# Routing half of a tile early, and a gather ring of 4 KB places, in a two-layer encoder on one core

## The chip, the core and the metric

The kernel is one program on one core of a Trainium2 chip. Five engines run their own instruction streams in order: TensorE (PE, with its weight loads PEld), VectorE (DVE), ScalarE (ACT), GpSimd (POOL) and SyncE (SP). They meet on semaphores. Sixteen DMA engines move data between HBM and the on-chip memory for SP and POOL. The metric is device time in microseconds, the median of the runs; smaller is better.

## What is computed

Two request batches of 256 tokens and width 1024 pass through a trunk of two layers with shared weights. A layer adds a mixer (a state-space branch, SSD, beside windowed attention, merged by gates) and then a feed-forward part in which each token picks its experts:

```python
for l in range(DEPTH):
    hn = rms_norm(x, norm1_w[l]);  proj = hn @ w_in[l]
    y_ssd = ssd_branch(...);  y_att = attention_branch(...)
    merged = gates[:, :, 0] * (y_ssd @ w_ssd_out[l]) + gates[:, :, 1] * (y_att @ w_attn_out[l])
    x = x + merged @ w_out[l]
    x = x + peer_ffn(rms_norm(x, norm2_w[l]), w_query[l], sub_keys[l], expert_u[l], expert_v[l])
return rms_norm(x, final_norm_w)

def peer_ffn(xn, w_query, sub_keys, expert_u, expert_v):      # 8 heads, 128 keys a side, top 16
    q = (xt @ w_query).reshape(T, 8, 2, 128)
    s = einsum('thsk,snk->thsn', q, sub_keys)
    sv, si = top_k(s, 16)                                     # per token, head and side
    cand = (sv[:, :, 0, :, None] + sv[:, :, 1, None, :]).reshape(T, 8, 256)
    cv, ci = top_k(cand, 16)
    idx = si0[ci // 16] * 128 + si1[ci % 16];  g = softmax(cv)
    hid = gelu(einsum('td,thkd->thk', xb, expert_u[idx]))     # 128 experts for each token
    return einsum('thk,thkd->td', g * hid, expert_v[idx])
```

## The kernel before

**Passes.** Layer and batch make four passes m = 0 to 3, two tiles of 128 tokens each. A pass runs the stages `norm`, `ssd` (8 groups), `att` (4 pairs of heads), `mrg` (8 columns), `out`, `norm2`, `query` (16 projections and key scores) and `route`. Weights come over SP into a ring of six units.

**Slots.** The feed-forward part of a pass has 256 slots, 128 for each tile: one slot is one of the 8 x 16 choices, for all 128 tokens. For a slot POOL gathers 128 rows of 8 KB (u and v of an expert, 1 MB) by an indirect DMA (L576), DVE takes the dot product of u with the normed token (L1470), ACT makes gelu and weight (L1063, L1068), and the weighted v is added either on TensorE through a diagonal matrix (ACT L1076, two matmuls L871) or on DVE (L1479). The gathers go into a ring of NB = 8 buffers of 8 KB a partition. Gather n waits for the sum of slot n - 8 (`summed`), and POOL asks for it when it comes to slot n - 4 (AHEAD = 4).

**Order.** The slots of pass m - 1 are done during the mixer of pass m; those of the last pass follow it, in a tail. `BESIDE` deals slots to stages (name, first, last, number, percent of sums on TensorE), `deal` turns it into due places, and `together` puts each engine's slot work (`tick`) between its mixer steps at these places. The numbers in `EACH` order the work and make no time. DVE, ACT, PE and POOL each do their stream in order, so a slot whose gather is late holds the mixer work behind it on DVE.

**Routing.** `search` finds the best keys of a head and tile during `query`. `route(n, piece)` then picks the 16 best candidates of the heads of portion n in `PARTS` and makes the row numbers; its last piece releases `i_ok`, which the portion's first gather waits for. `gates` makes the softmax weights. In pass 0 tile 0 is routed as heads 0 to 3 (during `query`, 10 slots follow at once) and heads 4 to 7 (in `route`). In passes 1 to 3 all 8 heads of tile 0 are routed in 10 pieces in `route`, among 20 slots. Tile 1 is routed in ssd groups 0 to 3 of the next pass (`LATE_PIECES`), for the last pass in the tail.

**The normed tokens** `xn2` hold three tiles; both tiles of a pass are written in `norm2` from one broadcast load of the norm's weights (L565).

Of the kernel before, what the change touches and what calls it, by code (L numbers as in the profile page):

```python
# [8 lines left out]
U32 = mybir.dt.uint32  # L9
U16 = mybir.dt.uint16  # L10
ALU = mybir.AluOpType
# [66 lines left out]
NB = 8  # L78
LAG = 3
AHEAD = NB - LAG - 1  # L80
DIAGS = 5

# [13 lines left out]
PARTS = [(0, 0, 0, 4), (0, 0, 4, 8)] + [(m, t, 0, 8) for m in range(PASSES) for t in range(2) if m or t]  # L96
# [3 lines left out]
def part_of(p, k):  # L100
# [6 lines left out]
BESIDE = [("norm", 0, 1, 8, 60), ("ssd", 0, 2, 22, 80), ("ssd", 2, GROUPS, 70, 50), ("att", 0, 4, 65, 15), ("mrg", 0, 8, 42, 5),  # L107
          ("out", 0, 1, 11, 0), ("norm2", 0, 1, 5, 100), ("query", 0, 2 * PH + 1, 13, 0), ("route", 0, REST, 20, 100)]
# [23 lines left out]
LATE_PIECES = [(), (0,), (1,), (2,), (), (3,), (4,), (), (5,), (6,), (7,), (), (8,), (9,), (), ()]  # L132
LATE_STEPS = 4

LAST_ROUTE = 48
FINALS = {64: (0, 0), 68: (0, 1), 140: (1, 0)}
# [111 lines left out]
def build(nc, x_prompt, x_sample, consts, biases, rel, par, w_ssd, w_att, w_mrg, w_out, w_qry, w_uv,  # L248
          w_n2, w_final, y_prompt, y_sample):
    with ExitStack() as ctx:  # L250
# [36 lines left out]
        xn2 = sb("xn2", [P, 3, D])  # L287
        idx = sb("idx", [P, NT, SLOTS_T], U32)
        gate = sb("gate", [P, NT, SLOTS_T])
        hid = sb("hid", [P, SLOTS_P])  # L290
        gelu = sb("gelu", [P, SLOTS_P])
        wgt = sb("wgt", [P, SLOTS_P])
        diag = [sb(f"diag{n}", [P, P]) for n in range(DIAGS)]
        rows = [sb(f"rows{n}", [P, 2 * D]) for n in range(NB)]
        late_keys = sb("late_keys", [P, 4 * SLOTS_T])
        iota16 = sb("iota16", [P, 16], BF16)
# [31 lines left out]
        n2b = cut(D)  # L328
        after_n = used[0]
        first = rows[NB - 1]  # L330
# [68 lines left out]
        room = [routing_room(arena[:, late_room:while_heads]), routing_room(yT[:, 8:16, :].rearrange("p c t -> p (c t)"))]  # L399
        used[0] = while_heads  # L400
        v16x16 = [cut(4 * SLOTS_T), late_keys[:, :]]
        work = [cut(4 * SLOTS_T), late_keys[:, :]]
        v16 = [w[:, 0:2 * SLOTS_T].rearrange("p (h i k) -> p h i k", h=PH, i=2) for w in v16x16]
        x16 = [w[:, 2 * SLOTS_T:].bitcast(U32).rearrange("p (h i k) -> p h i k", h=PH, i=2) for w in v16x16]
        pij = [w.bitcast(U32).rearrange("p (n k) -> p n k", n=4) for w in work]
        pf = [w.rearrange("p (n k) -> p n k", n=4) for w in work]
        idh = [w[:, 0:2 * SLOTS_T].rearrange("p (n k) -> p n k", n=2) for w in work]
        row = [w[:, 2 * SLOTS_T:3 * SLOTS_T] for w in work]
# [37 lines left out]
        out_mm, x_mid, n2_in = count("out_mm", 1), count("x_mid", 2), count("n2_in", 16)  # L446
        q_ev, q_s, q_sv = count("q_ev", 16), count("q_s", PH), count("q_sv", PH)
        k_v, i_ok, s_d, s_e, s_v2 = (sem(n) for n in ("k_v", "i_ok", "s_d", "s_e", "s_v2"))
        xn_ok = count("xn_ok", 2)
        g_in = [sem(f"g_in{n}") for n in range(NB)]  # L450
# [71 lines left out]
        def _(pool):  # L522
# [10 lines left out]
            def mixer(m):  # L533
# [4 lines left out]

                yield place("ssd", 0, 0.5)
# [23 lines left out]
                yield place("norm2", 0, 0.2)  # L563
                pool.wait_ge(x_mid.sem, x_mid.at(m, 2))
                pool.dma_start(n2b, w_n2[m // 2].partition_broadcast(P)).then_inc(n2_in.sem, 16)  # L565

            def gather(n):

                p, k = n // SLOTS_P, n % SLOTS_P
                t = 2 * (p % 2) + k // SLOTS_T  # L570
                s = k % SLOTS_T
# [4 lines left out]
                nc.gpsimd.indirect_dma_start(  # L576
                    out=rows[n % NB][:, :], out_offset=None, in_=w_uv,
                    in_offset=bass.IndirectOffsetOnAxis(ap=idx[:, t, s:s + 1], axis=0)).then_inc(g_in[n % NB], 16)

            def tick(p, k):  # L580
# [5 lines left out]
                if n + AHEAD < PASSES * SLOTS_P:  # L586
                    gather(n + AHEAD)

# [1005 lines left out]
```

## Time and profile before

| | |
|---|---|
| time, median of 3 runs | 4046.07 us (4044.48 to 4049.7) |
| profiled execution, span | 5878.7 us; no other time of this execution is given |
| TensorE's granted clock in it | 0.555 |
| busy: PE, DVE, ACT, POOL | 5726.4, 2887.4, 1648.5, 1285.3 us |
| moved by DMA | 1444.45 MB, of which 1024 gathers of 1 MB |

The span is from the first to the last instruction of one profiled execution. [...] The profiled execution took 1.45 times the median of the runs, so its times are not those of the runs, and the text has to say what carries over.

### The profile page before, as it was taken

What the parts mean: (1) busy time and instruction counts of PE and PEld (TensorE: products, weight loads), DVE (VectorE), ACT (ScalarE), POOL (GpSimd) and SP (SyncE); (2) the same over time, 40 slices, a digit from 0 to 9 for tenths busy, and PEclk for the clock granted to TensorE, in tenths of its full rate; (3) what the DMA queues carried; (4) which work ended last, traced back from release to release, by engine and by line L of the source; (5) the groups of instructions that cost most, each with busy time, mean ns of one, the idle gap of its engine ahead of it and who ended that gap; (6) DMA issues with size and microseconds to landing.
All of it is one profiled execution on the core that took longest, in us unless ns stands there. A gap on an engine that the chain in (4) does not pass through costs nothing.

```text
span 5878.7 us, 40315 instructions
## 1 busy us (share of the span) xinstructions
PE 5726.4 (97%) x13374; PEld 2787.7 (47%) x13374; DVE 2887.4 (49%) x5745; ACT 1648.5 (28%) x4216; POOL 1285.3 (22%) x1094
## 2 busy tenths in 40 slices
PE   9999999999999998999999999899999999899999
PEld 5555555444444545444445545344445555222222
DVE  3321003665555455756555555756555554744443
ACT  3431101344422211244432211245422211222222
POOL 0000000222222221322222221322222221334343
PEclk6555555555555555555555555555555555555555
DMA  4222222767777775767777775777777775899997
GB/s 155 93 102 81 73 90 95 267 238 266 261 275 268 274 280 202 285 245 280 273 272 297 283 291 190 280 256 271 271 268 308 281 290 191 315 350 342 345 342 281
DMA packets 212948, 1444.45 MB, mean 246 GB/s; under 512 B 27256, under 2 KB 27256, under 8 KB 46340
## 3 DMA queue, kind: packets, MB, share of 16 engines
q0 software_dynamic: 164976, 1133.94, 52.0%
q1 hardware_dynamic: 47632, 307.80, 14.4%
q8 instruction: 107, 1.75, 0.1%
q14 instruction: 101, 0.83, 0.0%
q10 hardware_dynamic: 132, 0.12, 0.0%
HBM read 1439.31 MB, written 7.13 MB: 246 GB/s over the span
## 4 chain that ended last, share of the span: by engine, by line
PE 96%; DVE 2%; ACT 1%; issue 1%; DMA 0%; SPq 0%; ACTq 0%; DVEq 0%
PE banks L609 52%; PE sums L871 21%; PE banks L871 7%; PE banks L748 5%; PE banks L827 3%; PE banks L669 2%; PE banks L736 1%; PE banks L786 1%; PE banks L778 1%; PE banks L694 1%; PE banks L844 1%; DVE x L1479 1%; DVE rows L1470 0%; PE banks L637 0%; PE banks L700 0%
## 5 line engine op out<-in xcount | busy, mean ns | idle before, releaser
L609 PE MATMUL banks<-hT,ring 128*128 128x256 f32 x6656 | 2608.4, 583 | 4.7 <-DVE arena L1316 3.9
L609 PEld LDWEIGHTS banks<-hT,ring 128*128 128x128 f32 x6656 | 1507.5, 228 | 1151.7 <-issue 734.0
L576 POOL DMA_INDIRECT rows<-in_w_uv,idx x1024 | 1237.6, 1209 | 3600.3 <-PE sums L871 1981.3
L1470 DVE CUSTOM_DVE_ANT_0 rows<-rows,xn 128x1024 f32<-128x1024 f32 x1024 | 1241.6, 1220 | 530.8 <-DMA rows<-in_w_uv,idx 528.0
L871 PE MATMUL sums<-rows,diag 128*128 128x512 f32 x1612 | 1285.2, 970 | 70.0 <-ACT diag L1076 47.9
L1479 DVE SCALAR_TENSOR_TENSOR x<-rows,wgt,x 128x1024 f32<-128x1024 f32 x493 | 632.0, 1282 | 234.8 <-ACT wgt L1068 234.0
L871 PEld LDWEIGHTS sums<-rows,diag 128*128 128x128 f32 x1612 | 369.2, 232 | 791.7 <-issue 683.2
L1281 DVE SCALAR_TENSOR_TENSOR arena<-banks,pr,arena 128x254 f32<-128x254 f32 (+1 forms) x512 | 246.8, 482 | 354.6 <-ACT arena L965 340.9
L1063 ACT ACTIVATE gelu<-hid 128x2 f32<-128x2 f32 x512 | 102.9, 201 | 1100.7 <-DVE hid L1470 1099.3
L609 PE MATMUL banks<-yT,ring 128*128 128x256 f32 x1024 | 400.2, 582 | 0.0
L871 PE MATMUL banks<-rows,diag 128*128 128x512 f32 x512 | 393.7, 966 | 0.0
L609 PEld LDWEIGHTS banks<-yT,ring 128*128 128x128 f32 x1024 | 231.0, 226 | 165.5 <-issue 99.7
L748 PE MATMUL banks<-ring,hT 128*128 128x384 f32 x512 | 299.9, 769 | 0.0
L1378 DVE CUSTOM_DVE_ANT_1 arena<-banks,arena 128x768 f32<-128x768 f32 x64 | 61.0, 953 | 407.7 <-PE banks L736 407.7
L1068 ACT ACTIVATE wgt<-gelu,gate 128x1 f32<-128x1 f32 x1024 | 245.9, 287 | 16.7
L871 PEld LDWEIGHTS banks<-rows,diag 128*128 128x128 f32 x512 | 115.6, 226 | 278.0 <-issue 267.7
L937 ACT ACTIVATE arena<-arena 128x128 f32<-128x128 f32 x768 | 230.7, 387 | 0.6
L1076 ACT ACTIVATE diag<-cst,wgt 128x128 f32<-128x128 f32 x531 | 199.9, 393 | 68.2 <-PE banks L871 41.3
L965 ACT ACTIVATE arena<-banks,pr 128x256 f32<-128x256 f32 x128 | 71.7, 560 | 467.6 <-PE banks L609 467.6
L827 PE MATMUL banks<-ring,arena 128*128 128x512 f32 x256 | 198.2, 967 | 0.0
L748 PEld LDWEIGHTS banks<-ring,hT 128*128 128x128 f32 x512 | 112.9, 224 | 176.0 <-issue 173.1
L1316 DVE SCALAR_TENSOR_TENSOR arena<-arena,pr,banks 128x256 f32<-128x256 f32 x64 | 27.9, 478 | 326.3 <-PE banks L669 326.3
(205 smaller groups left out, 2955.8 us busy)
## 6 DMA issues: line engine op xcount, KB each, us to landing
ring<-in_w_ssd SPq DMA_DIRECT2D x96, 1024.0 KB, 5.4
ring<-in_w_att SPq DMA_DIRECT2D x64, 1024.0 KB, 6.1
ring<-in_w_mrg SPq DMA_DIRECT2D x52, 1024.0 KB, 8.4
arena<-a_rows POOLq DMA_DIRECT2D x32, 1024.0 KB, 7.6
ring<-in_w_qry SPq DMA_DIRECT2D x32, 1024.0 KB, 4.8
arena<-bias_tiles POOLq DMA_DIRECT2D x16, 1152.0 KB, 7.3
ring<-in_w_out SPq DMA_DIRECT2D x16, 1024.0 KB, 7.0
rows<-in_w_uv,idx POOLq DMA_INDIRECT x1024, 6.8
```

The lines of the kernel that those rows point to most:

```text
L576: nc.gpsimd.indirect_dma_start(out=rows[n % NB][:, :], out_offset=None, in_=w_uv, in_offset=bass.IndirectOffsetOnAxis(ap=idx[:, t, s:s + 1 ...
L609: mm = pe.matmul(out, w[:, k * P:(k + 1) * P], rhs[:, k0 + k, :], start=start and k == 0, stop=stop and k == n - 1)
L669: mm = pe.matmul(pb(4)[64 * (r % 2):64 * (r % 2) + 64, q * SEQ:(q + 1) * SEQ], xtok[:, si, r * HD:(r + 1) * HD], E[:, r, P + si * SEQ:P + ...
L748: mm = pe.matmul(pb(t, 3 * P), hT[:, k, t * P:(t + 1) * P], w[:, k * 3 * P:(k + 1) * 3 * P], start=(k == 0), stop=(k == KD - 1))
L827: mm = pe.matmul(pb(2 + 2 * t + nh), mT[:, k, t * P:(t + 1) * P], ring_of(u)[:, nh * 512:(nh + 1) * 512], start=k == 0, stop=k == KD - 1)
L871: mm = pe.matmul(sum_banks(p, t)[:, h, :], diag[e % DIAGS][:, :], rows[n % NB][:, D + 512 * h:D + 512 * h + 512], start=q == mine[0], stop ...
L937: ins = act.activation(Eb[:, r, k, :], Eb[:, r, k, :] if src is None else src, ACT.Exp, bias=bneg[:, si, col:col + 1])
L1068: act.activation(wgt[:, q:q + 1], gelu[:, q:q + 1], ACT.Copy, scale=gate[:, t, q % SLOTS_T:q % SLOTS_T + 1]).then_inc(g_w, 1)
L1076: act.activation(diag[e % DIAGS][:, :], ident, ACT.Copy, scale=wgt[:, q:q + 1]).then_inc(d_ok, 1)
L1281: ins = v.scalar_tensor_tensor(out=acc, in0=pb(j)[:, lo + o:lo + o + w], scalar=pr[:, col:col + 1], in1=acc, op0=ALU.mult, op1=ALU.add)
L1470: v.tensor_tensor_reduce(u, u, xn2[:, (n // SLOTS_T) % 3, :], 1.0, 0.0, ALU.mult, ALU.add, hid[:, k:k + 1]).then_inc(u_done, 1)
L1479: v.scalar_tensor_tensor(out=xo, in0=rows[before % NB][:, D:], scalar=wgt[:, q:q + 1], in1=xo, op0=ALU.mult, op1=ALU.add).then_inc(v_dve, 1)
```

## The change

Tile 0 is routed in two portions in every pass: heads 0 to 3 in 8 pieces during the last four heads of `query` (`FIRST_PIECES`), heads 4 to 7 (portion SECOND) in ssd groups 0 and 1 of the next pass, tile 1 (THIRD) in groups 1 to 3. The stage `route` keeps slots and `gates`. The deal moves 9 slots: `route` 20 to 14, `query` 13 to 12, ssd groups 0 and 1 22 to 20, `att` 65 to 70, `mrg` 42 to 44, `out` 11 to 13. In the last pass SECOND and THIRD are routed in the tail.

The ring becomes 17 places of 4 KB and one more at the end. Gather n takes two neighbouring places, the u half lying where an older v half was or the other way round; it waits for the dot product of slot n - 7 and the sum of slot n - 10. POOL asks six slots ahead, four for slots of the last pass. To make room `xn2` holds two tiles, written in place over a loaded copy of the weights: tile 0 in `norm2`, tile 1 in ssd group 1 of the next pass (`late_rows`), from two loads a pass. `idx` and `gate` hold two tiles, `hid`, `gelu` and `wgt` 16 slots.

```diff
-NB = 8
 LAG = 3
-AHEAD = NB - LAG - 1
+AHEAD = 6
+LAST_AHEAD = 4
+U_AGAIN = AHEAD + 1
+V_AGAIN = AHEAD + LAG + 1
+PLACES = U_AGAIN + V_AGAIN
+STEP = pow(V_AGAIN, -1, PLACES)
...
-PARTS = [(0, 0, 0, 4), (0, 0, 4, 8)] + [(m, t, 0, 8) for m in range(PASSES) for t in range(2) if m or t]
+PARTS = [(m, *part) for m in range(PASSES) for part in ((0, 0, 4), (0, 4, 8), (1, 0, 8))]
...
-BESIDE = [("norm", 0, 1, 8, 60), ("ssd", 0, 2, 22, 80), ("ssd", 2, GROUPS, 70, 50), ("att", 0, 4, 65, 15), ("mrg", 0, 8, 42, 5),
-          ("out", 0, 1, 11, 0), ("norm2", 0, 1, 5, 100), ("query", 0, 2 * PH + 1, 13, 0), ("route", 0, REST, 20, 100)]
+BESIDE = [("norm", 0, 1, 8, 60), ("ssd", 0, 2, 20, 80), ("ssd", 2, GROUPS, 70, 50), ("att", 0, 4, 70, 15), ("mrg", 0, 8, 44, 5),
+          ("out", 0, 1, 13, 0), ("norm2", 0, 1, 5, 100), ("query", 0, 2 * PH + 1, 12, 0), ("route", 0, REST, 14, 100)]
...
-LATE_PIECES = [(), (0,), (1,), (2,), (), (3,), (4,), (), (5,), (6,), (7,), (), (8,), (9,), (), ()]
+FIRST_PIECES = {4: (0, 1), 5: (2, 3), 6: (4, 5), 7: (6, 7)}
+SECOND, THIRD = 1, 2
+LATE_PIECES = [((SECOND, 0), (SECOND, 1)), ((SECOND, 2),), ((SECOND, 3), (SECOND, 4)), ((SECOND, 5),),
+               ((SECOND, 6), (SECOND, 7)), (), ((THIRD, 0), (THIRD, 1)), ((THIRD, 2),),
+               ((THIRD, 3),), ((THIRD, 4),), ((THIRD, 5), (THIRD, 6)), (),
+               ((THIRD, 7),), ((THIRD, 8),), ((THIRD, 9),), ()]
...
-LAST_ROUTE = 48
-FINALS = {64: (0, 0), 68: (0, 1), 140: (1, 0)}
+LAST_SECOND = {2 * n + 2: n for n in range(8)}
+LAST_SECOND_GATES = 24
+LAST_THIRD = {4 * n + 27: n for n in range(10)}
+LAST_ROUTE = 74
+FINALS = {80: (0, 0), 84: (0, 1), 140: (1, 0)}
...
+        def row_of(n):
+            first = n * STEP % PLACES
+            return rows_all[:, first * D:(first + 2) * D]
...
+                if m:
+                    yield place("ssd", 0, 0.3)
+                    late_norm_rows(m - 1)
...
-                yield place("norm2", 0, 0.2)
-                pool.wait_ge(x_mid.sem, x_mid.at(m, 2))
-                pool.dma_start(n2b, w_n2[m // 2].partition_broadcast(P)).then_inc(n2_in.sem, 16)
+                yield place("out", 0, 0.2)
+                if m:
+                    pool.wait_ge(u_done, SLOTS_P * (m - 1) + SLOTS_T)
+                norm_rows(m, 0)
...
-                if n >= NB:
-                    summed(pool, n - NB)
+                if n >= U_AGAIN:
+                    pool.wait_ge(u_done, n - U_AGAIN + 1)
+                if n >= V_AGAIN:
+                    summed(pool, n - V_AGAIN)
...
-                if n + AHEAD < PASSES * SLOTS_P:
-                    gather(n + AHEAD)
+                last = (PASSES - 1) * SLOTS_P
+                upto = min(max(min(n + AHEAD, last - 1), n + LAST_AHEAD), PASSES * SLOTS_P - 1)
+                for due in range(asked[0] + 1, upto + 1):
+                    gather(due)
+                asked[0] = max(asked[0], upto)
...
+                        if m and g == 1:
+                            late_rows(m - 1)
...
+                    if m:
+                        for n in FIRST_PIECES.get(h, ()):
+                            route(part_of(m, 0), n)
...
-                now = part_of(m, SLOTS_T - 1)
-                pieces = PIECES_OF[PARTS[now][3] - PARTS[now][2]]
-                for n in range(pieces):
-                    yield place("route", n * REST / pieces)
-                    route(now, n)
-                yield place("route", REST)
-                gates(now)
+                yield place("route", 3)
+                if m:
+                    gates(part_of(m, 0))
```

## Rows read from the trace of the kernel before

**Rows 1.** The span with the granted clock, and the page's lines of engines and clock.

```profile
core 0: 5878.7 us, clock 0.555
PE 5726.4 (97%) x13374; PEld 2787.7 (47%) x13374; DVE 2887.4 (49%) x5745; ACT 1648.5 (28%) x4216; POOL 1285.3 (22%) x1094
PEclk6555555555555555555555555555555555555555
```

**Rows 2.** Windows by pass: length, busy by engine (count), granted clock, DMA share, GB/s.

```profile
core 0: us, PE busy (x) PEld busy (x) DVE busy (x) ACT busy (x) POOL busy (x), PEclk, DMA share, GB/s
0.00:932.00 932.00, 909.39 (x2478) 503.42 (x2478) 180.11 (x331) 199.44 (x453) 18.49 (x27) 0.57 0.29 98
932.00:1048.50 116.50, 114.75 (x336) 73.68 (x336) 55.83 (x303) 14.36 (x30) 7.61 (x8) 0.55 0.39 149
1048.50:1085.00 36.50, 31.66 (x42) 9.87 (x42) 30.77 (x120) 15.69 (x39) 10.06 (x9) 0.54 0.72 256
2413.80:3748.50 1334.70, 1296.33 (x3168) 657.04 (x3169) 766.65 (x1469) 413.75 (x1022) 319.53 (x270) 0.55 0.72 268
5083.00:5879.00 796.00, 787.16 (x1024) 231.27 (x1022) 341.75 (x617) 187.72 (x657) 304.94 (x249) 0.55 0.91 334
```

**Rows 3.** Windows of pass 2 by stage, in order from norm to route.

```profile
2413.80:2433.50 19.70, 16.41 (x56) 11.85 (x57) 11.51 (x18) 8.79 (x18) 4.13 (x4) 0.52 0.88 348
2433.50:2570.00 136.50, 136.50 (x316) 68.00 (x316) 73.36 (x176) 44.28 (x110) 25.78 (x25) 0.55 0.64 231
2570.00:2692.00 122.00, 122.00 (x289) 59.64 (x288) 84.30 (x141) 58.88 (x140) 30.61 (x25) 0.56 0.70 258
2692.00:2935.00 243.00, 243.00 (x576) 118.23 (x575) 143.74 (x216) 109.06 (x268) 57.04 (x52) 0.56 0.75 276
2935.00:3255.00 320.00, 316.23 (x858) 157.90 (x858) 179.09 (x266) 92.48 (x241) 86.29 (x70) 0.55 0.74 283
3255.00:3480.80 225.80, 225.80 (x591) 131.47 (x586) 109.53 (x153) 52.83 (x109) 53.74 (x42) 0.56 0.76 286
3480.80:3534.00 53.20, 52.52 (x69) 15.14 (x67) 25.38 (x33) 4.56 (x17) 11.79 (x11) 0.56 0.69 276
3534.00:3556.00 22.00, 10.66 (x25) 6.19 (x26) 20.50 (x30) 8.19 (x19) 7.29 (x6) 0.51 0.90 319
3556.00:3676.60 120.60, 120.13 (x333) 72.62 (x331) 56.09 (x254) 14.16 (x42) 13.76 (x13) 0.56 0.50 175
3676.60:3748.50 71.90, 53.09 (x69) 15.99 (x69) 63.15 (x186) 20.51 (x61) 29.10 (x25) 0.54 0.88 330
```

**Rows 4.** Windows at the switch from pass 1 to 2 with the fullest DMA engines.

```profile
2364.00:2384.00 20.00, 20.00 (x27) 5.81 (x26) 18.08 (x65) 6.00 (x25) 8.05 (x8) 0.56 0.99 395
2414.00:2424.00 10.00, 6.71 (x20) 4.57 (x20) 10.00 (x16) 7.29 (x17) 0.94 (x1) 0.50 1.00 408
```

**Rows 5.** DVE over one routing of 8 heads (pass 1) and one of 4 (pass 0).

```profile
2348.30:2409.60 61.30, 54.39 (x146) 0.54 0.88 336
1054.60:1077.00 22.40, 21.65 (x81) 0.55 0.73 260
```

**Rows 6.** The same two windows, L1470 alone; then the sums in the first.

```profile
2348.30:2409.60 61.30, 24.34 (x41) 0.54 0.88 336
1054.60:1077.00 22.40, 8.71 (x15) 0.55 0.73 260
...
L1479 DVE SCALAR_TENSOR_TENSOR x<-rows,wgt,x 128x1024 f32<-128x1024 f32 x6 | 7.7, 1279 | 0.2
L1460 DVE TENSOR_TENSOR x<-x,sums 128x1024 f32<-128x1024 f32 x1 | 1.2, 1221 | 3.2 <-PE sums L871 3.2
```

**Rows 7.** DMA issues: size and median us to landing; then POOL's gathers over the run.

```profile
rows<-in_w_uv,idx POOLq DMA_INDIRECT x1024, 6.8
arena<-in_w_n POOLq DMA_DIRECT2D x4, 512.0 KB, 6.3
...
L576 POOL DMA_INDIRECT rows<-in_w_uv,idx x1024 | 1237.6, 1209 | 3600.3 <-PE sums L871 1981.3 <-DVE x L1479 1189.9 <-PE banks L871 211.8
```

**Rows 8.** TensorE's slot sums in pass 2; its largest wait, passes 1 to 3.

```profile
L871 PE MATMUL sums<-rows,diag 128*128 128x512 f32 x356 | 288.6, 971 | 20.4 <-ACT diag L1076 12.5 <-DVE hT L1235 7.9
...
PE sums L871 <- ACT diag L1076: 43.1, 4, 12.6
```

More of the change, by code:

```diff
@@ L286, in build @@
         rstdB = sb("rstdB", [P, SEQ])
[L287 to L292, printed above, removed]
+        xn2 = sb("xn2", [P, 2, D])
+        idx = sb("idx", [P, 2, SLOTS_T], U32)
+        gate = sb("gate", [P, 2, SLOTS_T])
+        hid = sb("hid", [P, HID])
+        gelu = sb("gelu", [P, HID])
+        wgt = sb("wgt", [P, HID])
         diag = [sb(f"diag{n}", [P, P]) for n in range(DIAGS)]
-        rows = [sb(f"rows{n}", [P, 2 * D]) for n in range(NB)]
+        rows_all = sb("rows", [P, (PLACES + 1) * D])
+        def row_of(n):
+            first = n * STEP % PLACES
+            return rows_all[:, first * D:(first + 2) * D]
         late_keys = sb("late_keys", [P, 4 * SLOTS_T])
+        second_keys = sb("second_keys", [P, 2 * SLOTS_T])
         iota16 = sb("iota16", [P, 16], BF16)
@@ L327, in build @@
         junk = cut(D)
-        n2b = cut(D)
-        after_n = used[0]
-        first = rows[NB - 1]
+        first = row_of(AHEAD)
         rel_w, hot_rel, mask_rel, row_rel = first[:, 3 * RW:3 * RW + NG * 8], first[:, 0:RW], first[:, RW:2 * RW], first[:, 2 * RW:3 * RW]
@@ L1052, in mixer @@
                 key_scores(PH - 1)
-                yield place("route", REST - 1)
-                softmax(part_of(m, SLOTS_T - 1))
+                yield place("route", 2)
+                if m:
+                    softmax(part_of(m, 0))
             def tick(p, k):
@@ L1090, in _ @@
                 tick(PASSES - 1, k)
[L1091 removed]
+                if k == LAST_SECOND_GATES - 3:
+                    softmax(len(PARTS) - 2)
+                if k == LAST_ROUTE - 3:
                     softmax(len(PARTS) - 1)
@@ L1135, in search @@
                 v.wait_ge(q_sv.sem, q_sv.at(m, h + 1))
-                best16(steps[0], [keys[:, t, 2 * h + i, :] for i in range(2)], [v16[t][:, h, i, :] for i in range(2)],
-                       [x16[t][:, h, i, :] for i in range(2)])
+                of = next(n for n in range(3) if PARTS[n][1] == t and PARTS[n][2] <= h < PARTS[n][3])
+                g = h - PARTS[of][2]
+                best16(steps[0], [keys[:, t, 2 * h + i, :] for i in range(2)], [v16[of][:, g, i, :] for i in range(2)],
+                       [x16[of][:, g, i, :] for i in range(2)])
                 steps[0] += 7
@@ L1145, in route @@
                 hs, ks = slice(lo, hi), slice(lo * TOPK, hi * TOPK)
-                cand, half, bits, b16, cvh, ci, over, iint = room[t]
+                of = n % 3
+                own, mine = slice(0, H), slice(0, H * TOPK)
+                cand, half, bits, b16, cvh, ci, over, iint = room[of]
                 def link(ins):
@@ L1341, in mixer @@
                         if m and g < LATE_STEPS:
-                            for n in LATE_PIECES[4 * g + j]:
-                                route(part_of(m - 1, SLOTS_T), n)
+                            for of, n in LATE_PIECES[4 * g + j]:
+                                route(3 * (m - 1) + of, n)
                         if g == 0 and j == 2:
@@ L1478, in tick @@
                         v.wait_ge(v_dve, dve_sums(p, q) - 1)
-                    v.scalar_tensor_tensor(out=xo, in0=rows[before % NB][:, D:], scalar=wgt[:, q:q + 1], in1=xo,
+                    v.scalar_tensor_tensor(out=xo, in0=row_of(before)[:, D:], scalar=wgt[:, q % HID:q % HID + 1], in1=xo,
                                            op0=ALU.mult, op1=ALU.add).then_inc(v_dve, 1)
@@ L1502, in _ @@
                 tick(PASSES - 1, k)
-                if k % 4 == 2 and k // 4 < PIECES_OF[PH]:
-                    route(len(PARTS) - 1, k // 4)
+                if k == 4:
+                    late_rows(PASSES - 1)
+                if k in LAST_SECOND:
+                    route(len(PARTS) - 2, LAST_SECOND[k])
+                if k == LAST_SECOND_GATES:
+                    gates(len(PARTS) - 2)
+                if k in LAST_THIRD:
+                    route(len(PARTS) - 1, LAST_THIRD[k])
                 if k == LAST_ROUTE:
```

120 lines of the change are left out of this document (68 added, 52 removed).

## The prediction

> **What bounds it now.** I read the page's first two parts, then the windows by pass, then one middle pass by stage, and last the rows of the work that moves.
>
> The page shows TensorE busy for 97% of 5878.7 us at a granted clock of 0.555, near the lower of its two levels [rows 1]. The timed runs take 4046 us, less than TensorE's busy time alone, so they cannot have had this clock: 5726.4 x 0.555 / 4046 = 0.786 is the least that fits. The reader is to see that the profile shows what each stage has to do, and not which engine limits the runs. I take the upper level for the runs, where TensorE's work costs its busy time x 0.555 (an estimate; nothing here shows that level under load), and test it by a sum. DVE's times stand as they are. DMA is bytes over the best rate that a row shows: 395 GB/s with the engines 0.99 busy, 408 at 1.00 [rows 4]; I use 408.
>
> Stage by stage in pass 2 [rows 3], the largest of PE x 0.555, DVE and bytes / 408 (31.5 MB in ssd groups 0 and 1, that is 136.5 us x 231 GB/s):
>
> - norm 19.7 and norm2 22.0, chains of small steps, kept whole
> - ssd 0-1: DMA 77.3 (PE 75.8, DVE 73.4); ssd 2-3: DVE 84.3 (DMA 77.1); ssd 4-7: DMA 164.4 (DVE 143.7)
> - att: DMA 222.0 (DVE 179.1); mrg: DMA 158.3; out: DMA 36.0
> - query: PE 66.7 (DVE 56.1, DMA 51.7); route: DVE 63.2 (DMA 58.2)
>
> Together 913.9. Three such passes are 2742. Pass 0 [rows 2]: 909.4 x 0.555 + 22.6 idle = 527, then 114.8 x 0.555 + 1.8 = 65, then DVE's 31; 623. The tail moves 265.9 MB: 652. The sum is 4017, 0.7% below the median; the rest is the finish and refills, which I leave alone. So in the runs the DMA engines bound the long stages, and DVE three short ones. That the clock is the upper level is my choice by this fit: at 0.8 the same sum has PE at 83 in query, 95 in ssd 0-1 and 654 in the first 932 us, and comes to 4277.
>
> [...]
>
> **The change part by part.** A gather is 128 rows of 8 KB, 1.049 MB, 2.57 us at 408 GB/s.
>
> Routing. One 8-head routing with its gates costs DVE 54.39 - 24.34 - 7.7 - 1.2 = 21.2 us, one of 4 heads 21.65 - 8.71 = 12.9 [rows 5, 6]. Two halves are 25.8, so 4.7 more a pass. The first half (12.3 without gates) goes into query, the second into ssd 0-1.
>
> - route: DVE 63.2 - 21.2 + 0.6 (gates) - 6 slots x 1.2 = 35.4; DMA 58.2 - 6 x 2.57 = 42.8, which now binds: -20.4.
> - query: DVE 56.1 + 12.3 - 2.5 = 65.9, just under PE's 66.7: 0. What hides it is the projections; if search and pieces cannot overlap them, it costs up to 12.3.
> - ssd 0-1: DVE 73.4 + 12.9 + 6.1 (three pieces of tile 1, 1.5 + 2 x 2.3) - 10.7 (the five that stood there, 1.5 + 4 x 2.3) + 1.2 (`late_rows`) - 3.7 (two slots) = 79.2: +1.9. Here 2.3 is a pair of heads, the difference of the two routings less their common parts, an estimate. ssd 2-3: two pairs more, 88.9: +4.6.
> - att, mrg, out: 5, 2 and 2 slots at 2.57, +12.9, +5.1, +5.1; one more load of 512 KB, 1.3 in out. norm2: -1.2.
>
> That is +9.3 a pass.
>
> The ring. A stage not bound by DMA lets gathers land ahead, as many as may be under way: 4 x 2.57 = 10.3 us before, 15.4 after. Before, query's spare time runs into route, which DVE binds, for nothing, and ssd 2-3 saves 7.2 in the next groups. Besides, no gather of the next pass can start until route's last piece. After, query has 66.7 - 49.1 = 17.6 spare, so route's DMA falls to 27.4 and DVE's 35.4 binds (-7.4); ssd 0-3 has 168.1 of DVE against 150.6 of DMA, 17.5 spare, so the later groups get 15.4. In all 22.8 against 7.2, and the pass comes to +9.3 - 15.6 = -6.3; three are -18.9.
>
> Pass 0: DVE's 30.8 loses 12.9, DMA's 9.3 MB are 22.9: -7.9. Tail: route's spare 8.0 fetches three of its gathers, as the first half is indexed: -8.0. The tail's two routings, 34 us of DVE beside 64 slots x 1.3, lie under 64 x 2.57 = 164 of DMA: 0. Four ahead there instead of six: 0, since the waits of `gather` alone bound it.
>
> Waits. POOL's wait for the dot product of slot n - 7 comes six slots late, and one for n - 10 replaces that for n - 8; behind them stand only gathers and the loads of decay rows and norm weights. The load for tile 0 moves ahead of norm2, from `out`, and waits for slots long done. `late_rows` waits for a load issued some 0.8 group, over 30 us, before; it lands in 6.3 [rows 7], or some 22 behind six gathers: 0. If it is late, DVE stands, with the convolutions behind it, for the difference. ACT has one softmax more a pass, at 414 us busy of 1335: 0. SP's queue keeps its loads; they share the engines with two gathers more, priced between nothing and two gathers' 5 us at a weight load that TensorE waits for; I take nothing, as TensorE's largest wait in these passes, 43.1 us in all, is for a slot's diagonal [rows 8]. Neighbouring 4 KB places against whole buffers: no row bears on it, nothing to one gather's spread; I take nothing.
>
> Sum: -18.9 - 7.9 - 8.0 = -34.8, and 4046 - 35 = 4011 us.
>
> The same against the profiled execution itself, where TensorE binds: of 92 slots dealt to TensorE less 3, 89, a pass keeps 83, at 288.6 / 89 = 3.24 us [rows 8] 19.5 less a pass, 58 in three; TensorE's 12.5 us wait at route stays. So its span would be about 5815, 1.1% less, if it got the same clock again. It stands 1.45 to 1 to the median; the shares, 0.9% and 1.1%, agree.
>
> **The rivals.**
>
> *The ring recovers more.* POOL waited 3383 us for sums [rows 7] and DVE's mixer steps come unevenly, so four under way may drain within stages where my sum has DMA full. With DMA never idle a middle pass is 357.7 MB / 408 = 877 and 1.3 for the load, against 906.7 (913.9 - 7.2): -28.5 x 3 - 15.9 = -101, 3945. Against it: the sum already meets the median with little idle left.
>
> *Depth adds nothing.* A gather lands in 6.8 us at the median [rows 7], and 6.8 / 2.57 is under three, so four already keep the engines busy. Then the moved slots eat what routing saves: with a third of the ring's 15.6 left the total is 4011 + 31 = 4042, no change; this is also how the change would fail to do what it says.
>
> [...]
>
> *Slower: DVE becomes the bound early in ssd.* The second half and `late_rows` land where DVE already has 157.7 us of work in four groups whose DMA needs 154 [rows 3]. If gathers do not run ahead more than before there and query does not hide the first half, a pass costs 9.3 + 12.3 = 21.6 more: 65 - 7.9 = +57, 4103. With query hidden it decides where less than 9.3 - 2.6 = 6.7 us a pass of the 15.6 is saved (pass 0's 7.9 over three), and by over 0.2% below 4.0. For it: DVE's work is in order, and its share at the upper clock is 767 of 914. Against it: att and mrg have 40 us of DVE spare.
>
> **How the numbers follow.** My forecast, 3990 to 4035 by itself: 0.38. More recovered: 0.24. No change: 0.14. Slower: 0.24. About 0.2%, 8 us, is what a measurement of this kernel can tell from no change. So faster 0.62, same 0.14, slower 0.24. The range reaches to the cases' far ends, less the last part of each: 3930 (the deep case with a rate slightly above 408) to 4090.
>
> **What would show it.** Right: PE's slot sums 332 in a middle pass for 356; their unbroken run after query shorter by six slots, with the next pass's gathers issued before norm; in ssd 0-3 DVE near 168 us; DMA share in query above 0.50. Wrong: DVE waits at `late_rows`; DVE idle before L1470 for landings growing in att and mrg, which would mean that the moved slots cost in full; query longer than 120 us by the first half; or a time below 3950, which would mean that the runs lost to a draining ring what I ascribe to the rate.

## The result, and the profile after

The changed kernel takes 4091.9 us (median of 4 runs, 4088.3 to 4092.3) against 4046.2: a ratio of 1.0104, interval 1.0090 to 1.0118. It is slower by 1.0%, where the forecast was 4011; its time lies 2 us above the range. The forecast missed it by 81 us.

Its page, with the granted clock of the profiled execution:

```profile
core 0: 4090.3 us, clock 0.933
PE 3394.9 (83%) x13298; PEld 2352.7 (58%) x13298; DVE 2911.0 (71%) x5870; ACT 1628.0 (40%) x4206; POOL 1190.9 (29%) x1098
PEclk9999999999999887999999887999999978999999
GB/s 203 176 156 138 140 132 364 363 361 395 410 420 420 421 299 335 372 379 420 421 421 420 421 310 325 361 377 420 419 421 420 421 309 319 421 422 421 421 421 351
```

The profile on record of the kernel before was taken at a clock of 0.555 [rows 1], so its stages cannot be laid beside these. The kernel before was profiled once more, without an edit; it was then granted 0.943, and the kernels below 0.931 to 0.948:

```profile
core 0: 4046.4 us, clock 0.943
PE 3429.1 (85%) x13374; PEld 2355.2 (58%) x13374; DVE 2877.5 (71%) x5745; ACT 1625.8 (40%) x4216; POOL 1235.2 (31%) x1094
GB/s 199 173 159 127 154 142 294 392 372 391 402 420 425 426 312 354 381 392 416 403 425 424 426 320 348 385 389 408 402 426 425 426 286 365 424 427 427 427 427 357
```

The two levels of the prediction are, in these traces, a granted clock of 1.00 and of 0.50: here 0.50 for 460 of the 4046.4 us and 1.00 for the rest. The trace on record was at 1.00 for its first 29 us alone, then at 0.555 for 5646 us and at 0.50 for 204.

Two things are to be seen. TensorE is 85% busy and not 97%: at this clock it does not bind the kernel. And where the DMA engines are full, in the 36th to 39th slice, in the last pass, the kernel before moves 427 GB/s and the changed one 421 or 422. Both ask for the same 128 rows of 8 KB in each gather there, so some 1.4% of rate is lost in the transfer itself.

Pass 2 in four windows (norm's transposes to norm2's, to the first key scores, to the last, to the next norm's transposes), the kernel before and then the changed one; columns as in [rows 2]:

```profile
1572.90:2330.10 757.20, 664.74 (x2745) 481.42 (x2745) 630.88 (x1010) 371.32 (x905) 271.32 (x230) 0.94 0.99 406
2330.10:2357.00 26.90, 21.40 (x77) 15.60 (x78) 14.40 (x20) 6.44 (x21) 6.45 (x6) 0.81 0.95 382
2357.00:2413.40 56.40, 55.88 (x281) 48.05 (x279) 49.37 (x228) 12.78 (x37) 11.58 (x10) 1.00 0.77 294
2413.40:2487.00 73.60, 35.00 (x69) 13.38 (x69) 69.57 (x212) 20.56 (x61) 33.24 (x25) 0.81 0.82 322
```

```profile
1585.00:2370.10 785.10, 669.11 (x2745) 485.29 (x2745) 661.11 (x1099) 376.68 (x920) 267.69 (x240) 0.92 1.00 405
2370.10:2395.10 25.00, 21.61 (x77) 15.70 (x78) 12.87 (x20) 5.99 (x18) 5.66 (x6) 0.76 0.88 338
2395.10:2458.10 63.00, 58.63 (x281) 50.04 (x279) 55.34 (x275) 12.28 (x36) 8.91 (x9) 0.95 0.68 250
2458.10:2513.60 55.50, 21.03 (x45) 8.84 (x44) 45.66 (x118) 16.75 (x46) 22.73 (x17) 0.71 0.77 304
```

The long stages grew by 28 us, the stretch of key scores by 6.6, and the stretch behind it shrank by 18. The number of slot sums and the landing time, which answer to [rows 8] and [rows 7]:

```profile
L913 PE MATMUL sums<-rows,diag 128*128 128x512 f32 x332 | 173.2, 655 | 69.5 <-ACT diag L1121 62.8 <-DVE hT L1299 6.7
...
rows<-in_w_uv,idx POOLq DMA_INDIRECT x1024, 15.8
```

The sums are the 332 that the prediction named; more slots have moved into the stages where DVE adds them. A gather now takes 15.8 us from issue to landing, since six queue where four did (12.2 in the second profile of the kernel before).

### The profile page after: what moved, and what is told of

Read it like the earlier page. It is cut to its first block, busy times and chain, and to the rows that moved or that the text cites. A ratio compares the mean times of both kernels' runs of the same rounds, so it can differ in the third digit from the quotient of the medians.

```text
span 4090.3 us, 41292 instructions
## 1 busy us (share of the span) xinstructions
PE 3394.9 (83%) x13298; PEld 2352.7 (58%) x13298; DVE 2911.0 (71%) x5870; ACT 1628.0 (40%) x4206; POOL 1190.9 (29%) x1098
## 3 DMA queue, kind: packets, MB, share of 16 engines
q1 hardware_dynamic: 47632, 307.80, 19.5%
## 4 chain that ended last, share of the span: by engine, by line
DMA 31%; DVE 25%; PE 25%; ACT 10%; issue 8%; POOL 1%; POOLq 0%; ACTq 0%; DVEq 0%
DMA rows<-in_w_uv,idx 29%; PE banks L651 15%; DVE rows L1530 6%; DVE x L1539 5%; ACT arena L979 3%; DVE arena L1345 3%; PE sums L913 3%; PE banks L790 2%; DVE arena L1371 1%; ACT L1107 1%; ACT L979 1%; PE banks L820 1%; DMA arena<-a_rows 1%; PE banks L828 1%; POOL rows L613 1%
## 5 line engine op out<-in xcount | busy, mean ns | idle before, releaser
L613 POOL DMA_INDIRECT rows<-in_w_uv,idx x1024 | 1141.2, 1114 | 2495.1 <-DVE x L1539 1224.0
L651 PE MATMUL banks<-hT,ring 128*128 128x256 f32 x6656 | 1502.4, 384 | 27.8 <-ACT arena L1024 17.1
L651 PEld LDWEIGHTS banks<-hT,ring 128*128 128x128 f32 x6656 | 1277.4, 193 | 280.4 <-issue 76.5
L913 PE MATMUL sums<-rows,diag 128*128 128x512 f32 x1536 | 771.5, 640 | 287.3 <-ACT diag L1121 264.8
L913 PEld LDWEIGHTS sums<-rows,diag 128*128 128x128 f32 x1536 | 299.5, 203 | 635.1 <-ACT diag L1121 326.7
L913 PE MATMUL banks<-rows,diag 128*128 128x512 f32 x512 | 238.2, 609 | 83.0 <-ACT diag L1121 83.0
L651 PE MATMUL banks<-yT,ring 128*128 128x256 f32 x1024 | 227.4, 380 | 0.0
L651 PEld LDWEIGHTS banks<-yT,ring 128*128 128x128 f32 x1024 | 195.6, 191 | 27.6 <-issue 0.9
L790 PE MATMUL banks<-ring,hT 128*128 128x384 f32 x512 | 175.1, 495 | 0.0
L869 PE MATMUL banks<-ring,arena 128*128 128x512 f32 x256 | 112.4, 599 | 10.7 <-ACT arena L1074 10.7
## 6 DMA issues: line engine op xcount, KB each, us to landing
rows<-in_w_uv,idx POOLq DMA_INDIRECT x1024, 15.8
```

The source lines that it names most:

```text
L613: nc.gpsimd.indirect_dma_start(out=row_of(n), out_offset=None, in_=w_uv, in_offset=bass.IndirectOffsetOnAxis(ap=idx[:, t, s:s + 1], axis=0 ...
L651: mm = pe.matmul(out, w[:, k * P:(k + 1) * P], rhs[:, k0 + k, :], start=start and k == 0, stop=stop and k == n - 1)
L790: mm = pe.matmul(pb(t, 3 * P), hT[:, k, t * P:(t + 1) * P], w[:, k * 3 * P:(k + 1) * 3 * P], start=(k == 0), stop=(k == KD - 1))
L869: mm = pe.matmul(pb(2 + 2 * t + nh), mT[:, k, t * P:(t + 1) * P], ring_of(u)[:, nh * 512:(nh + 1) * 512], start=k == 0, stop=k == KD - 1)
L913: mm = pe.matmul(sum_banks(p, t)[:, h, :], diag[e % DIAGS][:, :], row_of(n)[:, D + 512 * h:D + 512 * h + 512], start=q == mine[0], stop=q ...
```

## The experiments

Each time stands beside runs of the kernel before on the same chip, whose median was 4048 to 4050. A ratio with its interval is against those.

**First set: which part.** The kernel before, unedited, gave the second profile above:

> The kernel before, unchanged, for a profile at the clock of the timed runs (the changed kernel's profile was granted 0.933). Theory P (places: routing work was put where DVE already binds): DVE finishes query less than 10 us after TensorE's last key scores, where in the changed kernel it runs on for some 25 us, and ssd groups 0 to 3 take 40 to 43 us each where the changed kernel takes 43 to 48; the pass is some 15 us shorter than the changed kernel's 920. Theory R (ring: six gathers under way hurt): query and ssd 0 to 3 are alike, weight loads land earlier (under 8 us at the median where the changed kernel has 8.2 to 9.0), and the difference lies in att and mrg. Theory D (deal: nine slots moved to stages that DMA binds): att and mrg are shorter by about 13 and 5 us, the rest alike.

Measured: 4048.3 us. Then the changed kernel with four gathers ahead:

```diff
-AHEAD = 6
+AHEAD = 4
```

> The changed kernel with four gathers under way instead of six (ring of 13 places). Theory P: depth only helps, so 4092 to 4140. Theory R: the loss goes with the depth, 4040 to 4060. Theory D: no change, 4085 to 4100.

Measured: 4137.7 us, 1.0209 (1.0192 to 1.0226). Two gathers more under way are worth 46 us to the changed kernel. With four, a gather lands sooner:

```profile
rows<-in_w_uv,idx POOLq DMA_INDIRECT x1024, 10.9
```

Next, the changed ring with six ahead, but both portions of tile 0 routed in `route`, and tile 1's pieces and the deal where they were:

```diff
-                    if m:
-                        for n in FIRST_PIECES.get(h, ()):
-                            route(part_of(m, 0), n)
...
+                if m:
+                    for n in range(8):
+                        yield place("route", n * REST / 16)
+                        route(3 * m, n)
...
+                for n in range(8):
+                    yield place("route", (n + 8) * REST / 16 if m else n * REST / 8)
+                    route(3 * m + SECOND, n)
```

> The changed kernel's ring and six ahead, but both halves of tile 0 routed one after the other in the route stage, tile 1 and the deal of slots as before the change: the ring alone, with 4.7 us more DVE a pass for the split. Theory P: at or below the kernel before, 3990 to 4055. Theory R: stays at 4075 to 4110. Theory D: at or below the kernel before as well, since the deal is the old one; the next run tells P from D.

Measured: 4069.5 us, 1.0049 (1.0032 to 1.0066). The new places of the routing, with their deal, cost some 22 us, and even without them the ring, which should have gained, loses 19. And the changed kernel with the deal of before:

```diff
-BESIDE = [("norm", 0, 1, 8, 60), ("ssd", 0, 2, 20, 80), ("ssd", 2, GROUPS, 70, 50), ("att", 0, 4, 70, 15), ...
+BESIDE = [("norm", 0, 1, 8, 60), ("ssd", 0, 2, 22, 80), ("ssd", 2, GROUPS, 70, 50), ("att", 0, 4, 65, 15), ...
```

> The changed kernel with the deal of slots of before (route 20, query 13, ssd 0-1 22, att 65, mrg 42, out 11), routing where the change put it. Theory P: not better, 4090 to 4130, as slots come back to the stages that DVE binds. Theory R: 4085 to 4100. Theory D: back to 4040 to 4060.

Measured: 4088.8 us, 1.0090 (1.0073 to 1.0107). The nine moved slots by themselves change nothing that can be measured in the whole.

All three moved 421 or 422 GB/s in the last pass, like the changed kernel, and only the kernel before 427. What they share and it lacks is the ring's layout and its place in on-chip memory. Where the ring begins is read from the two programs as built, since the traces hold no addresses: `rows` from byte 108224 of a partition, and the first buffer of the kernel before from 117248. The 9024 bytes between them are what the tiles declared ahead of the ring have lost by their shapes: `xn2` 4096, `idx` and `gate` 1024 each, `hid`, `gelu` and `wgt` 960 each. 117248 is a multiple of 256; 108224 is 192 past one, and 64 past a multiple of 128. Whether that matters is for the runs to show.

**Second set: the address.** In the first run 64 bytes are left free ahead of the ring (`pad`); in the second 64 more behind it (`pad_behind`), so that the large tiles after it keep their distance from a multiple of 128:

```diff
+        sb("pad", [P, 16])
         rows_all = sb("rows", [P, (PLACES + 1) * D])
+        sb("pad_behind", [P, 16])
```

> The changed kernel with 64 bytes per partition left free ahead of `rows`, so that the places of the gathers, which begin at byte 108224 of a partition (64 past a multiple of 128), begin at 108288 (a multiple of 128); every tile allocated behind them moves by 64 bytes too. Theory A (the address): in the last pass, with the DMA engines busy throughout, the kernel before moved 427 GB/s and all four kernels with the new small tiles 421 or 422; the tiles that shrank in front of the ring moved its start off a multiple of 128 bytes, and that alone costs the 1.4%, on some 1340 MB up to 45 us. It expects 427 GB/s in the last pass and 4045 to 4060 us. Theory R (the layout): neighbouring 4 KB places are slower to write than whole buffers, or six under way disturb each other; the rate stays at 421 and the time at 4092. Theory W (work): the loss is DVE's moved routing alone; the rate may rise, but the time stays within 10 us of 4092.

> As the run before, and 64 bytes more left free behind `rows`, so that of the large tiles only the gathers' places change their place within 128 bytes (64 past a multiple, to a multiple); the tiles behind them move by 128 bytes and keep theirs. Theory A says the gathers, 80% of the bytes, make the difference: 427 GB/s in the last pass and within 8 us of the run before. If it is the loads of weights into the tiles behind instead, 421 to 422 and about 4092. Theory R and W expect 4092 and no change of the rate.

Measured: 4065.1 us, 1.0036 (1.0021 to 1.0050), and 4064.4, 1.0040 (1.0028 to 1.0053). Both are 27 us faster than the changed kernel, by free bytes alone. The rate line of the first:

```profile
GB/s 199 173 159 131 157 131 357 355 363 397 407 426 426 426 306 341 367 374 426 418 426 426 426 323 320 365 372 425 416 427 425 426 324 308 427 427 427 427 427 358
```

The reverse, the kernel before with its eight buffers 64 bytes further and no instruction changed:

```diff
+        sb("pad", [P, 16])
         rows = [sb(f"rows{n}", [P, 2 * D]) for n in range(NB)]
+        sb("pad_behind", [P, 16])
```

> The kernel before, with 64 bytes left free ahead of its eight buffers and 64 behind them: the buffers begin 64 bytes past a multiple of 128 and not at one, and all else keeps its place within 128 bytes. No instruction differs from the kernel before. Theory A: 421 to 422 GB/s in the last pass and 4046 plus 30 to 45 us, 4075 to 4092. Theories R and W: no change, 427 GB/s and 4046.

Measured: 4074.0 us, 1.0059 (1.0042 to 1.0076), 25 us slower, and its rate line falls to 420 to 422:

```profile
GB/s 204 175 159 127 147 137 299 383 375 394 403 418 419 421 304 358 389 391 413 402 421 420 420 305 353 390 392 413 401 421 420 421 279 373 420 422 422 421 422 342
```

Worked out from the traces' DMA records, for the 8 KB pieces of gathers in the last pass (3700 to 4000 us), with the start of the ring in each program as built:

```
kernel                        ring starts    mean of one (under 500 ns)   at exactly 309 ns
before                        256 n          309.0 ns                     100%
before, shifted               256 n + 64     313.5                        8%
changed                       256 n + 192    313.6                        8%
changed, four ahead           256 n + 192    313.5                        9%
changed, 64 bytes free        256 n          309.0                        100%
```

So depth and layout of the ring are cleared, and the address is shown, in both directions. The weights tell more of the multiple: their own ring begins at byte 41088 in both programs as built, 128 past a multiple of 256, and its 33280 pieces of 8 KB in the kernel before took 309 ns at the median, 93% of those under 500 ns exactly that. A start 128 past a multiple of 256 thus shows no cost here; the two that cost, 313.5 and 313.6 ns, lie 64 past a multiple of 128.

The last of the set is the ring with the routing's old places on this address:

> The ring of 4 KB places with six under way, but both halves of tile 0 routed in `route` and tile 1's pieces where they stood before, with 64 bytes left free ahead of `rows` as in the first run. Without them this took 4069.5. Theory A: 427 GB/s in the last pass and 30 to 45 us less, 4025 to 4040, so that the ring alone is worth 6 to 20 us against the kernel before. Theory R: 4069 as without them. Theory W: the address changes nothing and the rest of its loss against the kernel before, 23 us, is the ring's.

Measured: 4041.1 us, 0.9977 (0.9966 to 0.9988): 28 us less than without the free bytes, and faster than the kernel before.

**Third set: the places of the routing.** 17 us of the loss (4065 against 4048) still stand. First the ring alone, with all routing as before, tile 0 whole in `route`:

```diff
-PARTS = [(m, *part) for m in range(PASSES) for part in ((0, 0, 4), (0, 4, 8), (1, 0, 8))]
+PARTS = [(0, 0, 0, 4), (0, 0, 4, 8)] + [(m, t, 0, 8) for m in range(PASSES) for t in range(2) if m or t]
```

> The ring of 4 KB places with six under way on a multiple of 128 bytes, with every piece of the routing where the kernel before has it (tile 0 whole in `route` in the passes after the first). Against the run with both halves in `route`, 4041, it takes one 8-head routing for two of four heads. Theory S (the sum's price of the split, 4.7 us of DVE a pass where DVE binds): 14 us less, 4024 to 4031, and the ring alone is worth some 20 us against 4046. Rival H: the split costs nothing there since DVE is not what `route` waits for; 4041.

Measured: 4033.9 us (4025.4 to 4037.9), 0.9955 (0.9938 to 0.9972). The ring, with `late_rows` and the second load that make its room, is worth 14 us to the kernel before; routing the tile whole saves 7 of the 14 that the sum gave for the split, and the spread of its runs does not tell 7 from 14.

Then the changed kernel on the good address with the first portion's pieces behind the searches in place of between them:

```diff
                     for t in range(2):
                         search(m, t, h)
-                    if m:
-                        for n in FIRST_PIECES.get(h, ()):
-                            route(part_of(m, 0), n)
...
+                    for n in range(8):
+                        yield place("route", n * REST / 8)
+                        route(part_of(m, 0), n)
```

> The changed kernel on a multiple of 128 bytes (4065) with one edit: the first half's pieces and gates run after the query stage's searches, in `route`, and no longer between them. Theory C (the query stage hides the half, as the prediction had it): DVE has 12.9 us more in `route` and gets back little; three passes, 25 to 38 us more, 4090 to 4103. Theory Q (DVE is busy from the first key scores to the end of the stage, so that a piece in it is paid like one behind it): within 8 us of 4065, the query stage back to 56 us from 63 and `route` longer by what it lost.

Measured: 4048.6 us, 1.0000 (0.9991 to 1.0010). Putting the half where nothing was to hide it saved 16 us. Neither theory had this: if query had hidden the half, taking it out of query could not have saved time. Pass 2 with the half between the searches (64 bytes free), and behind them, in the four windows of above:

```profile
1579.80:2358.50 778.70, 664.63 (x2745) 482.98 (x2745) 661.21 (x1099) 376.37 (x920) 275.61 (x240) 0.93 0.99 407
2358.50:2382.90 24.40, 21.00 (x77) 15.41 (x78) 12.82 (x20) 5.98 (x18) 6.25 (x6) 0.84 0.92 360
2382.90:2445.90 63.00, 58.63 (x281) 50.07 (x279) 55.39 (x276) 12.29 (x36) 8.90 (x9) 0.95 0.69 250
2445.90:2501.40 55.50, 21.01 (x45) 8.88 (x45) 45.67 (x118) 16.77 (x46) 22.78 (x17) 0.71 0.77 306
```

```profile
1567.60:2347.30 779.70, 663.82 (x2744) 483.80 (x2744) 661.43 (x1099) 376.31 (x920) 269.02 (x240) 0.94 1.00 409
2347.30:2372.90 25.60, 21.77 (x76) 15.63 (x77) 12.92 (x20) 6.04 (x18) 5.69 (x6) 0.81 0.89 345
2372.90:2430.30 57.40, 56.19 (x281) 47.99 (x279) 50.24 (x245) 12.31 (x36) 8.89 (x9) 1.00 0.76 282
2430.30:2484.30 54.00, 24.23 (x44) 9.28 (x45) 50.80 (x150) 16.67 (x46) 20.51 (x17) 0.70 0.73 271
```

DVE has the same work in the last three windows, 113.9 and 114.0 us; the windows take 142.9 and 137.0. With the half between the searches, the waits of those windows' DVE (engine, line and releaser; total, times, longest) are:

```profile
DVE arena L1164 <- ACT arena L1083: 17.6, 3, 13.3
DVE rows L1531 <- DMA rows<-in_w_uv,idx: 6.3, 4, 2.2
```

L1164 is the search, L1083 ScalarE's copy of the key scores: DVE stands 13.3 us for the first of them and 3.6 for the second, and from there to the last key scores it is busy for at least 4.3 of every 5 us. The 6.3 us of waits for gathers come in the last window; with the half behind the searches there is no such wait. In the middle of the key scores stands this (5 us windows, and the waits of ScalarE there):

```profile
2420.00:2425.00 5.00, 5.00 (x25) 4.41 (x24) 4.93 (x31) 0.00 (x0) 0.22 (x1) 1.00 0.84 283
2425.00:2430.00 5.00, 1.10 (x6) 0.70 (x5) 5.00 (x20) 1.22 (x5) 0.00 (x0) 0.77 0.34 139
2430.00:2435.00 5.00, 5.00 (x17) 4.30 (x17) 4.73 (x23) 0.60 (x1) 2.11 (x2) 0.55 0.57 187
2435.00:2440.00 5.00, 5.00 (x26) 4.42 (x25) 4.90 (x35) 0.38 (x1) 0.00 (x0) 1.00 0.99 382
```

```profile
ACT gelu L1108 <- DVE hid L1531: 9.1, 1, 9.1
```

DVE is nearly full; ScalarE stands 9.1 us for a slot's dot product queued on DVE behind searches and a piece; its copies of the projections (L1089) come late, TensorE does 1.1 us of work in 5, and its granted clock is 0.55 for the next 5.

If DVE's idle stretch ahead of the first search is what the half should have filled, other work can fill it. The same kernel with four slots more in the stage, six ahead of the first search, and two fewer each in attention and merge:

```diff
-("att", 0, 4, 70, 15), ("mrg", 0, 8, 44, 5), ... ("query", 0, 2 * PH + 1, 12, 0)
+("att", 0, 4, 68, 15), ("mrg", 0, 8, 42, 5), ... ("query", 0, 3, 6, 0), ("query", 3, 2 * PH + 1, 10, 0)
```

> The changed kernel on a multiple of 128 bytes (4065) with another deal: 16 slots in query for 12, six of them before the first search, where DVE stood 13.3 us for the first key scores, and 2 slots fewer each in attention and merge, where the DMA engines are full. If the idle stretch of DVE at the query stage's start is what the half should have used (theory Q): 4 slots at 2.46 us of DMA less in the full stages, up to 29 us in three passes, 4036 to 4055. If TensorE sets the query stage (theory C): the slots add nothing to it either and the gain is the same 29. If DVE pays for them behind the last key scores, or the gathers have not landed so early: no change, 4060 to 4070.

Measured: 4033.4 us, 0.9962 (0.9947 to 0.9976), 32 us less. Its wait for key scores over the same windows:

```profile
DVE arena L1164 <- ACT arena L1083: 5.3, 2, 4.6
```

Its long stages of pass 2, against the 778.70 above:

```profile
1567.10:2336.10 769.00, 662.65 (x2744) 480.34 (x2744) 651.74 (x1087) 374.10 (x914) 265.17 (x236) 0.93 0.99 407
```

That is 9.7 us for four slots, and the other three windows together take 142.0 us for 142.9. So a full stage pays some 2.4 us for each slot that it holds, and DVE's idle stretch takes it for nothing. The theory had up to 29 for 12 slots at 2.46, and 32 were measured.

**Fourth set: combinations.** Both edits of the third set together:

> The first half behind the searches (4049 alone) and the deal with six slots ahead of the first search and two fewer each in attention and merge (4033 alone, with the half between the searches), on a multiple of 128 bytes. Theory I (the two are independent: the half's place costs 16, the full stages' slots are worth 32): 4065 - 16 - 32 = 4017. Theory J (both are one gain, the DVE time of query and route together): 4030 to 4035.

Measured: 4018.4 us, 0.9922 (0.9906 to 0.9939). They add up, theory I's 4017. The ring alone with the same kind of deal (63 and 40 slots in attention and merge, 6 and 11 in query):

> The ring alone (tile 0 routed whole in `route`, 4034) and four slots more in query, six of them ahead of the first search, two fewer each in attention and merge. DVE stands 12 to 13 us at that place in this kernel too. If a slot fewer in a full stage is worth 2.46 us: up to 29 us less, 4005 to 4020. If TensorE or DVE pays for them in query: 4030 to 4040.

Measured: 4003.3 us, 0.9881 (0.9865 to 0.9898), 31 us less than the ring alone. And the order of pieces and slots in the stage:

```diff
-("query", 3, 2 * PH + 1, 10, 0)
+("query", 3, 11, 10, 0)
```

> The run with slots early in query (4033, pieces of the half between the searches) with one edit: its other ten query slots are spread over the stage's units 3 to 11 in place of 3 to 17, so that none stands behind a piece of the half. Theory K (a piece delays a dot product, that delays ScalarE's copies, and TensorE stands and loses its clock): no stand in mid query, the stage back from 59 to 57 us, 4024 to 4030. Theory L (the half costs what DVE has to do, in whatever order): 4030 to 4037.

Measured: 4030.3 us (4026.6 to 4035.2), 0.9952 (0.9936 to 0.9969), against 4033.4 (4032.2 to 4035.3): not told apart, and the key scores of pass 2 take 60 us as with the other order (59.1). Theory K is not borne out: slots put ahead of the pieces do not shorten the stage. That fits theory L, DVE behind with its sum of work. In its last window DVE still waits 5.0 us for gathers.

Last, the deal in the kernel before, without any ring, and twice as many slots moved (61 and 38 in attention and merge, 8 and 13 in query) with the ring:

> The kernel before, eight buffers and four ahead, with four slots more in query (six of them ahead of the first search) and two fewer each in attention and merge; nothing else. If the deal's gain needs no ring (theory I): some 30 us less, 4015 to 4025. If six under way are what lets the slots land there: 4040 to 4050.

> The ring alone with eight slots moved from attention and merge to query in place of four (4003). If the stretch still has room: up to 29 us less again, 3975 to 3995. If DVE, with 49 us of the query stage's 56 busy before, is full with four: the query stage longer by what the full stages lose, 3995 to 4015.

Measured: 4030.5 us, 0.9955 (0.9939 to 0.9972), and 3993.1, 0.9861 (0.9845 to 0.9878). The deal is worth 19 us to the kernel before and 31 with the ring, so neither theory of the first had it whole: it needs no ring, and the ring makes more of it. The second is the fastest version, 56 us under the kernel before; eight slots bring 41 where four brought 31. By the traces the long stages of the three passes fall by 24 us more with eight than with four, and the stretches from norm2 to the next norm grow by 13, so DVE's idle stretch is nearly full.

## Why the prediction was wrong

The lengths of the parts, from transposes to transposes, the tail from the last pass's first dot product, where pass 3 ends (worked out from the traces; changes against the kernel before):

| | pass 0 | norm to norm2, passes 1, 2, 3 | norm2 to next norm | tail |
|---|---|---|---|---|
| before, us | 664.8 | 738.6, 757.2, 758.7 | 156.0, 156.9, 151.9 | 648.8 |
| predicted | -7.9 | +21.5 each | -27.8 each | -8.0 |
| changed, 64 bytes free | -9.6 | +29.7, +21.5, +20.7 | -13.5, -14.0, -15.3 | -2.9 |
| the same, half behind the searches | -12.8 | +27.7, +22.5, +20.7 | -20.5, -19.9, -20.2 | +1.2 |
| changed | -9.7 | +34.2, +27.9, +25.8 | -12.7, -13.4, -14.2 | +5.7 |
| changed, four ahead | -9.7 | +45.4, +36.8, +36.9 | -8.3, -8.3, -8.1 | +5.3 |

**The reading of the clock was right.** The upper level, 1.00, held for most of the time (a mean of 0.931 to 0.948 in every later profile), and the DMA engines are 0.99 busy in the long stages of pass 2. The sum's 913.9 us for a middle pass were 914.1 in pass 2. Its 408 GB/s are near the 406 that these stages move on the mean; in the last pass the rate is 427.

**"Neighbouring 4 KB places against whole buffers ... I take nothing" is the first step that failed.** It looked at the layout of the places, and the price was in where the ring begins: 27 us. Of the miss of 81 it is a third. Without it the kernel is still 0.36% slower than before. The smaller `hid`, `gelu` and `wgt`, three tiles of 64 bytes in front of the ring, were part of the change.

What the traces show is the time of a piece by where the ring begins, here at the destination: starts at 64 and at 192 past a multiple of 256 both took 1.5% longer than 309.0 ns, 313.5 and 313.6, and the weights' start at 128 took no longer than 309. Why a start costs was not shown, and starts other than these were not tried.

**"Query ... 65.9, just under PE's 66.7: 0" is the second, and the larger.** DVE's work was forecast well: it fell by 18.0 in the sum, by 19.5 in the trace (133.3 to 113.9 us in the last three windows). But two sums were compared as if DVE could work from the stage's first instant. It stands 13.3 us for the first key scores, so 66.7 - 13.3 = 53 us were there for 65.9. The trace on record showed this wait, at the lower clock (norm2 and query of pass 2; its longest, 23.9 us, begins with query), and the second profile of the kernel before shows it at the upper one (norm2 to the next norm):

```profile
DVE arena L1116 <- ACT arena L1040: 64.6, 7, 23.9
DVE arena L1116 <- ACT arena L1040: 17.5, 2, 12.2
```

From norm2 to the next norm 27.8 us a pass were to be saved, and 14.3 were, 40 less over three passes. With the half behind the searches the saving is 20.2, about what DVE's work fell by: 7.6 a pass are thus work that query was to hide and did not. The other 5.9 come with the pieces between the searches, and no term had them. They appear as DVE's waits for gathers after the last key scores of pass 2: 6.3, 6.3, 5.7 and 5.0 us in four runs with the pieces between the searches (the changed kernel, with 64 bytes free, with early slots, with slots before the pieces), none in the two with the half behind them. The sum had the contrary there: query's spare time was to fetch ahead for `route`, 7.4 us. But over the key scores the DMA engines moved 250 GB/s where the kernel before moves 294; the sign "DMA share in query above 0.50" tells nothing, as the kernel before has 0.77 there. That the shortfall, 13.5, is near the 12.3 which the line named as its bound is luck, since it is made of these two. What makes the gathers late in that order, with ScalarE's stand and the lower clock beside it, is not settled by a run.

**The ring was sized too small.** The sum's 15.6 us a pass are six ahead in the new schedule (22.8) against four in the old one (7.2). With four in the new schedule the same terms give 10.3 for the later groups and still 7.4 in `route`, 17.7: six against four were then worth 5.1 a pass, 15 in all (an estimate from the prediction's terms). The run with four ahead lost 46, of which 31 in the long stages and 16 from norm2 to the next norm. That 46 is near the sum's 47 is luck. And the ring in the old schedule, which by these terms saves the same 7.2 with six as with four, gained 14. So stages that the sum had bound by DMA or DVE throughout also gain from depth. The long stages came out at +21.5 and +20.7 in passes 2 and 3 where +21.5 was forecast, but with depth worth more than forecast in them another term must have cost more; which one stays open. Pass 1 lost 8 more, and the tail gave 2.9 in place of 8.0; why stays open too. Pass 0 gave 9.6 for 7.9.

The parts close: 27 for the address, 40 from norm2 to norm, 8 for pass 1, 5 for the tail, less 2 for pass 0, are 78 of the 81; the kernel before took 2 us more in these runs than the median that the forecast started from.

**The rivals.** "Depth adds nothing" is out by the 46 us. "The ring recovers more" is out as a whole: the rate does reach 427, but in the kernel before too, and the ring alone brought 14 us and not 101; that depth is worth more than the sum had is what came true of it. The slower rival put DVE's bound in ssd and the first half in query; the half in query is what came true. The measured time lies near its 4103, but 27 us of that are the address, which it did not have. Had the first half's cover been checked against when DVE may begin, this rival would have weighed more. `late_rows`, the moved load and the queues, all taken at nothing, show no wait that grew: DVE's waits for gathers over passes 1 to 3 are 242.6 us before and 240.6 on the good address, those for decay rows 14.6 and 3.1, and there is none for the norm's weights at `late_rows`, nor one of TensorE for a weight load. One gain is seen: over the same passes POOL waited 34.7 us for row numbers in the kernel before, and not at all in the changed one on the good address.

## What to carry to other kernels

Work is hidden under another engine's stage only from the moment at which its own input is there, here 13.3 us after the engine was free for it: take the stage's first wait of the engine off before comparing sums. And an engine's idle stretch at a stage's start is worth filling with work that needs nothing from the stage, out of stages where another engine is full; here that alone gave 19 to 32 us. When small tiles shrink, look at what the change does to the start of a tile that many transfers write: 64 free bytes gave 27 us back here. And a number that agrees is no proof of a term: compare what the term says with the run that changes only that.

## What the runs showed of the hardware

An 8 KB piece of a gather into a ring that starts 64 or 192 bytes past a multiple of 256 took 313.5 to 313.6 ns in place of 309.0 where the DMA engines were full, and the core's rate was 421 to 422 GB/s in place of 427: 25 to 28 us of some 4050 in three pairs of kernels that differ in free bytes alone. The 8 KB pieces of the weights, whose ring starts 128 bytes past one, took 309 ns at the median in the kernel before. One core alone kept 427 GB/s from 3700 to 4000 us in the kernel before.
